# Eight-core backbone layer: a later wait for small loads, other places for two slabs, turns two groups behind, modulation slabs moved one job forward

## The edit

Four things are changed.

- VectorE waited for all six small loads (pick, bmT, flags, mask, sel, glagb) ahead of its first norm. Now it waits for them behind the row of modulation job 4, ahead of the first operation that reads one of them.
- From job 11 on the place of a slab is (13 - i) % 3 and was (i - 10) % 3. Job 11 (v, second half) goes to place 2 (last used by modulation job 3) and was in place 1 (last used by the k job, whose slab the bias rows read again); job 12 goes to place 1 and was in place 2. Job 13 stays in place 0. Beyond that every slab still replaces that of the job three before it.
- In the second v job the turn of a halo tile comes two groups behind its norm and came one behind; the shift of the first halo half comes one group later, and the last two turns stand on either side of the second half of the low-rank product.
- Modulation jobs 16 to 19, 12 to 15 and 8 stand one job earlier in most places; one stands behind the first halo job now and one behind conv 6 (it was conv 7). Jobs 9 to 11 and 20 to 23 are where they were.

```diff
 def place_of(i):
-    return PLACE[i] if i < len(PLACE) else (i - 10) % NSLAB
+    return PLACE[i] if i < len(PLACE) else (13 - i) % NSLAB
...
-    behind = {("halo", 1): 16, ("halo", 2): 17, ("g", 0): 18, ("g", 1): 19, ("conv", 0): 12, ("conv", 2): 13, ("conv", 4): 14, ("conv", 5): 15,
-              ("conv", 7): 8, ("outproj", 0): 9, ("outproj", 1): 10, ("outproj", 2): 11}
+    behind = {("halo", 0): 16, ("halo", 1): 17, ("halo", 2): 18, ("g", 0): 19, ("g", 1): 12, ("conv", 0): 13, ("conv", 2): 14, ("conv", 4): 15,
+              ("conv", 6): 8, ("outproj", 0): 9, ("outproj", 1): 10, ("outproj", 2): 11}
...
         for t in range(NT):
             steps.append(("group", t))
             steps.append(("norm", NT + t))
-            if t >= 1:
-                steps.append(("turn", NT + t - 1))
-            if t == 5:
+            if t >= 2:
+                steps.append(("turn", NT + t - 2))
+            if t == 6:
                 steps.append(("shift", 0))
-        steps += [("low", (0, 0)), ("low", (0, 1)), ("turn", 2 * NT - 1), ("shift", 1)]
+        steps += [("low", (0, 0)), ("turn", 2 * NT - 2), ("low", (0, 1)), ("turn", 2 * NT - 1), ("shift", 1)]
...
             dve.memset(shT[:], 0.0).then_inc(V.sem, V.tick())
-            dve.wait_ge(small2, 16 * 6)
             for i, (kind, n, _, nk, cols) in enumerate(JOBS):
                 if kind == "mod" and n in (4, 5, 6):
                     own_steps(first_steps(n))
...
                     mod_row(n)
+                    if n == 4:
+                        dve.wait_ge(small2, 16 * 6)
                     mod_columns(n)
```

## What the kernel has to compute

```python
mx = silu(c) @ w_mod + b_mod              # 6 vectors of 2048: sh1, sc1, gt1, sh2, sc2, gt2
hx = rmsnorm(x, norm1_g) * (1 + sc1) + sh1
q, k, v, g, lf, lb, cb, cc, cx = split_proj(hx @ w_in)
o = gla_bidir(q, k, v, la_f, la_b, s_f, s_b)          # chunked gated linear attention, both ways
mix = concat(norm(o) * silu(g), cb * conv3(cc * cx)) @ w_out
x = x + gt1 * mix
h2 = rmsnorm(x, norm2_g) * (1 + sc2) + sh2
x = x + gt2 * ((silu(h2 @ w_gate) * (h2 @ w_up)) @ w_down)
out = rmsnorm(x, final_g)
```

## Where the time went without the edit

| what | value |
|---|---|
| median of 3 runs | 1795.33 us (1794.79 to 1945.85) |
| profiled execution, its own time | 1791.21 us |
| its span, slowest core (all cores) | 1789.7 us (1778.3 to 1789.7) |
| TensorE busy | 1626.5 us (91%) |
| VectorE / ScalarE / GpSimd busy | 493.9 / 379.0 / 277.1 us |
| DMA in the chain that ended last | 9% |
| HBM read | 348.10 MB, 199 GB/s over the span |

### One profiled run, no edit

How to read it: one execution, slowest core, us unless ns; L and a number is a source line. 1 busy time by engine, 2 the same in 40 slices (tenths; PEclk the granted TensorE clock), 3 DMA queues, 4 the chain that set the end, 5 groups by cost and what they waited for, 6 DMA issues and landing times.

```text
span 1789.7 us, 21714 instructions; the slowest of 8 cores (1778.3 to 1789.7 us)
## 1 busy us (share of the span) xinstructions
PE 1626.5 (91%) x8242; PEld 770.8 (43%) x8242; DVE 493.9 (28%) x862; ACT 379.0 (21%) x710; POOL 277.1 (15%) x251
## 2 busy tenths in 40 slices
PE   0469859998899998998999999999999999999996
PEld 0334324445455453444444444444444444444442
DVE  0323214114565543225211122100221110220047
ACT  1411125228863231113200000011000000001124
POOL 1000000000000000233000054000252000450036
PEclk9679879999999999999999999999999999999998
DMA  9699594255456659886587435442344432354324
GB/s 171 177 159 163 112 201 118 48 95 94 83 109 116 136 100 223 191 154 109 105 154 131 81 71 106 83 94 42 65 83 94 94 66 53 71 95 94 74 80 153
DMA packets 51145, 199.09 MB, mean 111 GB/s; under 512 B 3436, under 2 KB 3812, under 8 KB 47588
## 3 DMA queue, kind: packets, MB, share of 16 engines
q0 software_dynamic: 43568, 159.59, 50.8%
q1 hardware_dynamic: 7476, 38.12, 6.1%
HBM read 348.10 MB, written 8.39 MB: 199 GB/s over the span
## 4 chain that ended last, share of the span: by engine, by line
PE 80%; DMA 9%; DVE 3%; ACT 3%; issue 3%; POOL 0%; SPq 0%; DVEq 0%; POOLq 0%; ACTq 0%
PE psf L416 54%; PE psf L780 14%; PE psf L769 3%; PE psf L423 2%; DMA slab<-w_in 2%; DMA glagb<-gla_norm_g 2%; DMA slab<-w_mod 2%; DMA slab<-w_out 2%; DMA xt<-xs 2%; PE psf L746 2%; PE psf L463 1%; ACT junkbc L795 1%; PE psf L514 1%; PE psf L473 1%; PE psf L410 1%
## 5 line engine op out<-in xcount | busy, mean ns | idle before, releaser
L416 PE MATMUL psf<-h2T,slab 128*128 128x512 bf16 x2688 | 582.0, 379 | 0.0
L416 PEld LDWEIGHTS psf<-h2T,slab 128*128 128x128 bf16 x2688 | 262.7, 98 | 319.2 <-issue 4.0
L1503 POOL TENSOR_TENSOR xres<-xres,etmp 128x512 f32<-128x512 f32 x160 | 212.9, 1335 | 257.6 <-DVE etmp L1315 251.1
L1053 ACT ACTIVATE sgate<-psf 128x512 bf16<-128x512 f32 x88 | 52.5, 597 | 779.9 <-PE psf L416 761.2
L1315 DVE TENSOR_TENSOR etmp<-psf,bc 128x512 f32<-128x512 f32 x160 | 110.0, 690 | 263.9 <-PE psf L780 174.0
L780 PE MATMUL psf<-slab,hT_lo 128*128 128x512 bf16 x768 | 181.4, 379 | 0.0
L416 PE MATMUL psf<-hxT,slab 128*128 128x512 bf16 x768 | 172.2, 382 | 0.0
L1475 DVE TENSOR_TENSOR hT_lo<-psf,sgate 128x512 bf16<-128x512 f32 x64 | 44.2, 691 | 335.6 <-PE psf L416 335.6
L780 PEld LDWEIGHTS psf<-slab,hT_lo 128*128 128x128 bf16 x768 | 75.1, 98 | 90.6
L416 PEld LDWEIGHTS psf<-hxT,slab 128*128 128x128 bf16 x768 | 74.8, 99 | 87.5 <-issue 4.4
L416 PE MATMUL psf<-slab,hxT 128*128 128x512 bf16 x384 | 90.5, 391 | 12.7 <-DMA slab<-w_in 12.7
(11 more groups left out here) (202 smaller groups left out, 1298.5 us busy)
## 6 DMA issues: line engine op xcount, KB each, us to landing
slab<-w_mod POOLq DMA_DIRECT2D x24, 2048.0 KB, 18.9
slab<-w_ffn_gate POOLq DMA_DIRECT2D x11, 2048.0 KB, 14.4
slab<-w_ffn_up POOLq DMA_DIRECT2D x11, 2048.0 KB, 14.3
slab<-w_in POOLq DMA_DIRECT2D x9, 2048.0 KB, 24.2
slab<-w_ffn_down POOLq DMA_DIRECT2D x12, 1536.0 KB, 10.6
xt<-xs SPq DMA_DIRECT2D x16, 1024.0 KB, 6.5
slab<-w_conv POOLq DMA_DIRECT2D x8, 1536.0 KB, 14.5
xres<-xs SPq DMA_DIRECT2D x8, 1024.0 KB, 26.0
```

The costliest lines, as they stand in the source:

```text
L416: ins = pe.matmul(ps, lhsT=lhs(k), rhs=rhs(k), start=(k == 0), stop=(k == KC - 1))
L1053: act.activation(out=sgate[:, c, half * 512:(half + 1) * 512], in_=B.of(kind, n, j)[:], func=AF.Silu).then_inc(A.sem, A.tick(kind, n, j))
L1503: pool.tensor_tensor(out=x, in0=x, in1=etmp[added[0] % 2][:], op=ALU.add).then_inc(G.sem, G.tick("res", added[0]))
```

## On the chip

Faster: a run takes 1.2% less time than it did.

The changed kernel takes 1773.74 us (median of 4, 1772.3 to 1775.3); the kernel before took 1795.06 us on the same chip (median of 4, one of them 1945.85). The ratio is 0.9883, with a 95% interval from 0.9864 to 0.9903: 21 us less, 1.2%. The profiled execution took 1772.3 us.

The account below looks back on a forecast made before the run. TensorE was taken to bound the kernel behind the first 300 us, with waits for transfers and norms ahead of that. Terms of 9, 12, 5 and 0 us sum to 26: 1795.3 - 26 = 1769 us, range 1757 to 1784.

Parts of the forecast that it names:

- place of the second v slab: Ahead of the second v job: the slab lands by about 220 us, before the first v job ends; 12 us less.
- Two other terms of the sum: The earlier norms at the start, forecast at 9 us less, and the halo turns in the second v job, 5 us less.
- a stretch that was put at nothing: The stretch that the moved modulation slabs cross, without slab waits and with DMA about half busy: forecast at 0.
- The earlier norms at the start: Start: norms some 20 us earlier, next tiles requested earlier, q load moved by about half of some 17 us; 9 us less.
- half of the 17 us of slack comes out: Start, 45 to 89 us: DMA six tenths busy leaves some 17 us; the q load can move by about half; 9 us less.
- what comes earlier shares a full pipe: Start: DMA engines over nine tenths busy up to 45 us, so norms some 20 us earlier do not gain 20 us.
- The turns two groups behind: Second v job: the distance hides arithmetic, not a late x tile; half of the 10.8 us wait for xn goes, 5 us less.
- The modulation jobs moved forward: Modulation slabs moved forward cross a stretch without slab waits, with DMA about half busy; forecast at 0.
- The risk named: Start and first halo jobs: earlier x tiles delay modulation slabs, halo jobs wait; some 30 us against 26 gained, 1800 us.

## Looking back

### Why the prediction was right

The forecast was 1769 us, 26 us or 1.5% less, within 1757 to 1784; measured were 1773.7 us, 21 us or 1.2% less. The main cause of the gain is the place of the second v slab. In the kernel before it replaced the k slab, which the k bias row reads once more at the end of the first v job; so its load was issued at 213.2 us, landed 22.2 us later, and TensorE stood idle for 12.7 us. In the new place it replaces the slab of modulation job 3, is issued at 195.3 us and lands behind work: from the start of the first v job to that of the second the cores need 38.7 us and needed 50.2. With the old places put back into the changed kernel the stretch was 49.9 us, a wait of 12.0 us stood there, and the ratio to the kernel before rose from 0.9883 (0.9864 to 0.9903) to 0.9959 (0.9944 to 0.9975), 13.6 us. With the new places alone the stretch was 38.9 us. Two other terms of the sum were too large, by 8 to 9 us together, and a stretch that was put at nothing gave 3.5 us at the median core; that these offset each other in part is luck.

- The place of the second v slab, forecast at 12 us: right. 11.5 us at the median core, 13.8 us on the slowest, 13.6 us by the ratio. The reasoning was to ask which earlier reader a load waits for, not how long it takes. What it left out is small: while TensorE waited its granted clock was 0.50, and the first 32 matmuls behind the wait took 8.6 to 10.0 us; without it they take 7.1, and with the new places alone the second v job was 1.2 us shorter for it.
- The earlier norms at the start, forecast at 9 us: the direction right, the size two to three times too large. The step that failed was the one from "the DMA engines are six tenths busy between 45 and 89 us" to "half of the 17 us of slack comes out". The q slab was issued at 84.9 us and not at 88.5 us; the norm of tile 7 moved by 3.4 us at the median core, and with the wait put back it moved back by 2.5 us, or by 3.5 to 4.3 us beside the other kernels of that chip. What the forecast left out is the place of tile 2 in its own queue. Asked for at 22.8 us instead of 47.3 us, it stood behind the six small loads, the last of which (glagb, 128 KB) lands at 46.7 us, and came at 53.5 us. With four of those loads asked for behind tile 7, tile 2 landed at 35.0 us, the norm of tile 7 came 7 us earlier still, and the kernel took 1764.3 us (ratio 0.9856, 0.9841 to 0.9872). The wait that was moved was the visible form of a queue that stayed as it was.
- The forecast said that what comes earlier shares a full pipe. For tile 2 that wasn't the limit: the DMA share was 0.93 in the first 46 us after the change, and with the four loads later, at 0.96, the same slabs were in flight and the tile came 18 us earlier. For the tiles behind it it was: of the 16 us that the norm of tile 2 then came earlier 7 reached tile 7.
- The turns two groups behind, forecast at 5 us: 2.5 us. With the distance of one put back the second v job took 57.6 us and not 55.1 (medians over the cores), and TensorE waited 12.1 us for xn in it and not 9.5. The job became 3.7 us shorter in all; 1.2 us of that came with the new places alone. That a good part of the wait would stay was foreseen, but the forecast took half of it away and the edit took a fifth (11.8 us before, 12.1 with the new places alone, 9.5 with the whole change, medians). That the two buffers of x hold the rest is argued; no run had a third.
- The modulation jobs moved forward, forecast at 0: wrong for the stretch, and not settled for the time. From halo to the first gate job the median core needs 553.3 us and needed 556.8; with the old order put back it was 557.5 us. The core ahead of each pair (0 and 1, 2 and 3, 4 and 5, 6 and 7) got 2.5 to 5.5 us, its wait for the output projection's slab falling from about 9 to about 4 us; the core behind got at most 2.5 us. With the old order back six of the kernel's eight times are about 3 us longer by their ratio to the kernel before, which is within the noise; the two others stand 20 us above them. Why the slab of the core ahead lands sooner was not tried.
- The risk named, that the halo jobs would wait for slabs that stand behind a modulation slab, did not come: TensorE waits for nothing from 276 to 389 us in the changed kernel.

The sum on the slowest core, from the two traces: start 1.6, second v slab 13.8, second v job 2.3, halo to gate 0.2, behind it 1.0, together 18.9 us of span; at the median core 2.0, 11.5, 3.7, 3.5 and 0.2, together 20.9 us, where the medians of the spans differ by 21.4. The terms of 4 us and less rest on stretches of the traces, which agree across the cores, and not on the times, whose intervals are as wide as the terms.

### What to carry to other kernels

When a load is late, follow back what its place waits for: the last reader of a slab can be a small operation behind the bulk of its job, and another place may cost nothing, as here. When a wait is moved off the first operation, look at what stands in the same queue behind the same loads; small loads that nobody reads soon belong behind the large ones that the chain hangs on. A DMA share below one says that there is slack, not that a chain with two buffers can use it. And compare all cores with all cores: the slowest core of either profile said that the wait for xn had hardly changed (10.8 and 10.2 us), the medians of eight said 11.8 and 9.5.

### What the runs showed of the hardware

Six small loads of 1 to 128 KB on SyncE's queue, asked for between 4.0 and 8.5 us beside three slab loads of another queue, landed one behind the other (22.9 us after its issue for 1 KB, 38.2 us for 128 KB in the changed kernel). The first part of these times isn't their own: tiles 0 and 1 stand ahead of them in the queue, and ScalarE starts on tile 1, as it lands, at 24.1 us. From there to 46.7 us the six, 0.25 MB together, had the queue. A tile of 1024 KB asked for behind them took 31 us; with four of them moved it took 12 us, and the 128 KB load, asked for behind tile 7, took 9.3 us. The Trainium skill, "DMA: Bandwidth & Descriptors", section "Queues, rings and completion order", states that every DMA engine goes round robin between its queues, packet by packet, and takes the descriptors of one queue in ring order. The trace agrees with the ring order: the tile waited behind loads that hold next to nothing. That the small loads are so slow because each of their pieces takes turns with a packet of the slabs would follow from the same section. The counts fit it, 771 packets of SyncE's queue and 766 of GpSimd's between 24 and 42 us; that it is the cause, no run here shows.

TensorE's granted clock was 0.50 while it waited for the second v slab and 0.82 in the 10 us behind (core 5 before); without the wait it was 1.00 there (core 0 after). The first 32 matmuls of the job took 8.6 to 10.0 us on the 16 cores of the two kernels with the wait and 7.1 us on all 48 cores of the six without it.

In every profiled execution one core of each of the pairs 0 and 1, 2 and 3, 4 and 5, 6 and 7 was ahead of the other, by 2.7 to 15.0 us, the even or the odd core by turns. In the two profiles of before and after the gap was 5.3 to 9.3 us (1781.6 and 1789.6 us on cores 0 and 1) and 12.5 to 14.1 us (1770.8 and 1756.7 us). Over all the executions that count the gaps of the two kernels overlap, 2.2 to 16.3 us before and 5.3 to 15.2 us after; the medians are 9.2 us (7.6 us on another chip) and 12.5 us. Of the 14.1 us, 8.3 are there when the second v job starts (220.3 and 212.0 us on cores 0 and 1), and 4.8 come from halo to the first gate job (557.0 and 552.2 us), where the slab of the output projection is awaited. The Trainium skill, "HBM Reference", section "Specifications (TRN2)", states that the two cores of an HBM domain share its bandwidth. The pairing in the trace fits that; no run here had one core of a pair alone, so it isn't shown. In these two profiles the slowest core, which sets the time, gained 18.9 us where the median core gained 21.4.
